# Stage ends without GpSimd's drain, and a reordered final norm, in an eight-core diffusion-step layer

**Trace summary.** One profiled execution on the slowest core, in us unless ns is written; L12 is line 12 of the kernel. 1 busy time (PEld: TensorE's weight loads), 2 busy tenths in 40 slices (PEclk: granted clock), 3 DMA queues, 4 the chain that ended last, 5 costly groups with the idle time before them and its releaser, 6 DMA issues. The chain is left out here.

```text
span 1032.8 us, 14956 instructions; the slowest of 8 cores (1022.4 to 1032.8 us)
## 1 busy us (share of the span) xinstructions
PE 907.9 (88%) x5761; PEld 796.4 (77%) x5765; DVE 540.8 (52%) x912; ACT 425.7 (41%) x853; POOL 207.8 (20%) x212
## 2 busy tenths in 40 slices
PE   4599999989989999999957887599669798999997
PEld 2278999968989999888845666478569697898885
DVE  2534367673023343201014785426665857999997
ACT  4353332322135544202113331334565447777674
POOL 0400000000000111101034562033224520111111
PEclk9799999989998999999989888858869989999998
DMA  8732554454465667514137601740045334676660
GB/s 268 254 122 89 168 165 123 150 190 160 139 217 155 206 214 227 164 51 128 41 85 214 184 1 29 213 146 1 1 145 187 123 123 163 202 230 231 219 242 24
DMA packets 63254, 154.77 MB, mean 150 GB/s; under 512 B 6032, under 2 KB 29728, under 8 KB 62496
## 3 DMA queue, kind: packets, MB, share of 16 engines
q1 hardware_dynamic: 57488, 132.91, 41.2%
q0 software_dynamic: 5696, 20.91, 5.2%
HBM read 133.50 MB, written 20.30 MB: 149 GB/s over the span
## 5 line engine op out<-in xcount | busy, mean ns | idle before, releaser
L992 DVE TENSOR_TENSOR wl<-raw,wh 128x1024 fp32r<-128x1024 f32 x58 | 70.9, 1225 | 188.9 <-ACT wh L876 188.7
L269 PE MATMUL acc<-uh,wh 128*128 128x274 f32 (+3 forms) x616 | 164.9, 322 | 2.4 <-issue 2.4
L269 PE MATMUL acc<-uh,wl 128*128 128x274 f32 (+3 forms) x616 | 162.9, 319 | 0.0
L269 PE MATMUL acc<-ul,wh 128*128 128x274 f32 (+3 forms) x616 | 162.6, 319 | 0.0
L269 PEld LDWEIGHTS acc<-uh,wh 128*128 128x128 f32 x616 | 115.1, 192 | 16.9 <-issue 16.8
L269 PEld LDWEIGHTS acc<-ul,wh 128*128 128x128 f32 x616 | 116.0, 191 | 0.0
L269 PEld LDWEIGHTS acc<-uh,wl 128*128 128x128 f32 x616 | 115.5, 191 | 0.0
L876 ACT ACTIVATE wh<-raw 128x1024 fp32r<-128x1024 f32 x58 | 61.4, 1060 | 113.1 <-DMA raw<-in_w_in_ch 105.2
L2580 PE MATMUL acc_o<-a_hi,wh_o 128*128 128x274 f32 x192 | 59.7, 311 | 13.1 <-DVE a_lo L2606 11.0
L3012 DVE SCALAR_TENSOR_TENSOR y<-gp,par,y 128x128 f32<-128x128 f32 (+1 forms) x176 | 66.9, 388 | 3.5 <-ACT gp L2904 1.7
L2580 PE MATMUL acc_o<-a_hi,wl_o 128*128 128x274 f32 x192 | 57.5, 300 | 0.0
(11 more groups left out here) (431 smaller groups left out, 1957.0 us busy)
## 6 DMA issues: line engine op xcount, KB each, us to landing
raw<-in_w_in_ch SPq DMA_DIRECT2D x53, 512.0 KB, 5.6
raw_u<-in_w_up SPq DMA_DIRECT2D x44, 512.0 KB, 4.8
raw<-in_w_ada SPq DMA_DIRECT2D x38, 512.0 KB, 6.5
raw<-in_w_o SPq DMA_DIRECT2D x24, 512.0 KB, 4.0
raw_d<-in_w_down SPq DMA_DIRECT2D x22, 512.0 KB, 4.8
scr_xbc<-branch POOLq DMA_DIRECT2D x10, 576.0 KB, 8.6
raw<-scr_xbc SPq DMA_DIRECT2D x9, 640.0 KB, 6.8
wa<-in_w_ada SPq DMA_DIRECT2D x10, 512.0 KB, 10.5
```

What stands on the lines that cost most here:

```text
L269: ins = pe.matmul(acc[:, bank, 0:n], w, act[:, kt, t0:t0 + n], start=(kt == 0 and s), stop=(last_k and e))
L992: dve.tensor_tensor(lo, w, hi.bitcast(F32), ALU.subtract).then_inc(lo_done, 1)
```

**Old kernel.**

- median of 3 runs: 1033.31 us
- the profiled execution's own time: 1034.57 us
- its span, slowest core (core 6): 1032.8 us
- spans of the eight cores: 1022.4 to 1032.8 us
- TensorE matmul busy: 907.9 us (88%)
- VectorE busy: 540.8 us (52%)
- ScalarE busy: 425.7 us (41%)
- GpSimd busy: 207.8 us (20%)
- busy in 521.30 to 529.76 us: TensorE, VectorE: 0.00, 0.00 us
- busy in the same stretch: ScalarE, GpSimd: 0.60, 0.54 us

**Reference program.**

```python
def rmsnorm(x, w):
    y = x * lax.rsqrt(jnp.mean(x * x, axis=-1, keepdims=True) + EPS)
    return y * w

def trunk_layer(h, mod, lp, states, on_grid):
    shift1, scale1, gate1, shift2, scale2, gate2 = jnp.split(mod, 6, axis=-1)
    u = rmsnorm(h, lp['norm_mix']) * (1.0 + scale1) + shift1
    mix, new_states = mixer(u, lp, ...)      # SSD and mLSTM, gated, w_out
    h = h + gate1 * mix
    u = rmsnorm(h, lp['norm_ffn']) * (1.0 + scale2) + shift2
    h = h + gate2 * conv_ffn(u, lp, on_grid) # (silu(conv(g)) * val) @ w_down
    return h, new_states

y_prompt, y_sample = rmsnorm(h_ctx, final_norm), rmsnorm(h_lat, final_norm)
```

**Change tried.** Every block is made with `no_gpsimd_drain=True`, and the barrier of `clear_sems` uses semaphores alone (`sem_only=True`). At the end of the feed-forward stage GpSimd's two multiplications by the norm weight and ScalarE's scaling of the second half are gone; VectorE multiplies `h_tok` by the inverse root and by the weight in one operation per half, and its work on the context is in another order.

```diff
 def clear_sems(nc, first=0):
     nc.clear_and_free_semaphores(OPEN[first:])
-    nc.all_engine_barrier()
+    nc.all_engine_barrier(sem_only=True)
     del OPEN[first:]
...
-        block = ctx.enter_context(nc.Block())
+        block = ctx.enter_context(nc.Block(no_gpsimd_drain=True))
...
         def _(sp):
-            for b, ready in enumerate((y_ready, t_scale)):
-                sp.wait_ge(ready, 1)
+            for b in range(2):
+                sp.wait_ge(y_ready, b + 1)
                 sp.dma_start(o["y"][:, b * 512:(b + 1) * 512], n_tok[:, b, :]).then_inc(o["stored"], 16)
...
         def _(act):
             act.activation(root_c[:, :], ss, ACT.Sqrt, bias=const(k, "eps"), scale=1.0 / D).then_inc(c_root, 1)
-            act.wait_ge(t_inverse, 1)
-            act.wait_ge(t_norm, 2)
-            act.activation(n_tok[:, 1, :], n_tok[:, 1, :], ACT.Copy, scale=root[:, :]).then_inc(t_scale, 1)
...
         def _(dve):
             link(dve.tensor_tensor(hc[:, :, :], c_sum, spread(k["mod"][:, 40:48, 0:1], cs), ALU.mult))
-            link(dve.tensor_tensor(hc[:, :, :], hc[:, :, :], h[:, :, WIN:M], ALU.add))
+            link.put(dve.tensor_tensor(hc[:, :, :], hc[:, :, :], h[:, :, WIN:M], ALU.add))
+            dve.wait_ge(t_square, 2)
+            dve.tensor_tensor(sums[:, 0:1], sums[:, 0:1], sums[:, 1:2], ALU.add).then_inc(s_added, 1)
+            link.sync()
             link(dve.tensor_tensor(sqc[:, :, :], hc[:, :, :], hc[:, :, :], ALU.mult))
             dve.tensor_reduce(sumc[:, :], sqc[:, :, :].rearrange("p i n -> p n i"), AX.X, ALU.add).then_inc(c_square, 1)
-            dve.wait_ge(t_square, 2)
-            dve.tensor_tensor(sums[:, 0:1], sums[:, 0:1], sums[:, 1:2], ALU.add).then_inc(s_added, 1)
+            dve.wait_ge(t_root, 1)
+            link.put(dve.reciprocal(root[:, :], root[:, :]))
             link(dve.tensor_tensor(hc[:, :, :], hc[:, :, :], spread(col(k, "final_norm", 0, KD).unsqueeze(2), cs),
                                    ALU.mult))
-            dve.wait_ge(t_root, 1)
-            dve.reciprocal(root[:, :], root[:, :]).then_inc(t_inverse, 1)
-            dve.wait_ge(t_inverse, 1)
-            dve.wait_ge(t_norm, 1)
-            dve.tensor_scalar(n_tok[:, 0, :], n_tok[:, 0, :], root[:, :], None, ALU.mult).then_inc(y_ready, 1)
+            dve.wait_ge(norm_in, 16)
+            dve.scalar_tensor_tensor(out=n_tok[:, 0, :], in0=h_tok[:, 0, :], scalar=root[:, :], in1=n_tok[:, 0, :],
+                                     op0=ALU.mult, op1=ALU.mult).then_inc(y_ready, 1)
             dve.wait_ge(c_root, 1)
-            link(dve.reciprocal(root_c[:, :], root_c[:, :]))
+            link.put(dve.reciprocal(root_c[:, :], root_c[:, :]))
+            dve.scalar_tensor_tensor(out=n_tok[:, 1, :], in0=h_tok[:, 1, :], scalar=root[:, :], in1=n_tok[:, 1, :],
+                                     op0=ALU.mult, op1=ALU.mult).then_inc(y_ready, 1)
+            link.sync()
             dve.tensor_tensor(hc[:, :, :], hc[:, :, :], spread(root_c[:, :].unsqueeze(1), cs), ALU.mult
                               ).then_inc(c_y, 1)
...
         def _(pool):
-            pool.wait_ge(norm_in, 16)
-            for b in range(2):
-                pool.wait_ge(t_ready, b + 1)
-                pool.tensor_tensor(n_tok[:, b, :], n_tok[:, b, :], h_tok[:, b, :], ALU.mult).then_inc(t_norm, 1)
-            pool.wait_ge(t_norm, 2)
+            pool.wait_ge(f_lo, FT)
```

More of the change, by code:

```diff
@@ L2737, in ffn @@
         (v_half, c_out, turned, held, norm_in, c_summed, c_square, c_ss, c_root, c_y, t_ready, t_square, s_added,
-         t_root, t_inverse, t_scale, t_norm, y_ready) = open_sems(
+         t_root, y_ready) = open_sems(
             nc, *["n3_" + n for n in (
                 "v_half", "c_out", "turned", "held", "norm_in", "c_summed", "c_square", "c_ss", "c_root", "c_y",
-                "t_ready", "t_square", "s_added", "t_root", "t_inverse", "t_scale", "t_norm", "y_ready")])
-        block = ctx.enter_context(nc.Block())
+                "t_ready", "t_square", "s_added", "t_root", "y_ready")])
+        block = ctx.enter_context(nc.Block(no_gpsimd_drain=True))
         LATENT, CONTEXT = slice(0, WIN), slice(WIN, M)
```

**Predicted.** TensorE bounds most of the kernel, but the change acts at stage ends, where every engine waits for the last. Sum: 5.8 + 0.2 + 0.4 = 6.4 us, from 1033.3 to 1026.9 us, range 1024.3 to 1030.6.

**Effect.** Run time went down by 0.6%.

| | before | after |
|---|---|---|
| median of 5 runs | 1033.31 us | 1026.91 us |
| ratio after to before, 95% interval | | 0.994 (0.9917 to 0.9962) |
| the profiled execution's own time | 1034.57 us | 1026.31 us |
| its span, slowest core | 1032.8 us (core 6) | 1024.5 us (core 7) |
| spans of the eight cores | 1022.4 to 1032.8 us | 1009.6 to 1024.5 us |

In each of these two profiles the idle time is the same on all eight cores to 0.01 us, so it may be compared across cores; spans may not, since they differ by some 10 to 15 us between cores. Averaged in this way the time went from 1032.24 to 1026.88 us, by 5.4 us, where the medians differ by 6.4.

A forecast was written before the change was run, and what follows sets the result against it.

The forecast's parts named there:

- The drain sets this seam, and 5.8 us go with it: End of the projections: GpSimd's drain alone holds TensorE; without it GpSimd signals at about 522.8 instead of 528.6, saving 5.8 us.
- The other seams give 0.2 us together: Other stage ends: they end with another engine or an awaited store, so they give some tenths, 0.2 us together.
- The next stage shifts as a whole: Stage after the projections: it issues its loads as TensorE frees buffers, so it was expected to shift as a whole.
- The end of the kernel gives 0.4 us: Kernel end: VectorE's addition comes 0.64 us sooner without GpSimd's work, against two three-operand operations; last store 0.4 us sooner.
- GpSimd might stay occupied whether drained or not: Projections' end: the store's software queue delays GpSimd's semaphore clearing just as long, giving 1034.0 us; slower was given 0.03.

**Why the prediction was right.**

The change made the kernel faster mainly because it took away one wait: GpSimd's drain at the end of the projections, which takes 6.35 us behind GpSimd's own last store and was the last thing that all engines waited for. With it left out there and nowhere else, TensorE's idle time fell from 8.48 to 2.48 us and the mean span of the eight cores by 6.1 us (standard error 1.2). With all of the change but this, the kernel took 0.999 times as long as before (0.9955 to 1.0025). The forecast was 1026.9 us and the measured median 1026.91; that they meet to 0.01 us is luck, as the steps show.

- **The drain sets this seam, and 5.8 us go with it.** Right, and a little more: the whole change takes 6.08 us (8.48 to 2.40), of which 0.08 us belong to the barrier by semaphores alone, since with only this drain kept the idle time was 8.40 us. The forecast let GpSimd signal only when its store was issued. It signals at once, some 0.6 us sooner than that, and its drain at the clearing of the semaphores gives 0.4 us of this back (544 ns instead of 163).
- **The other seams give 0.2 us together.** Too much: TensorE waits 1.71 us after the SSD scan both before and after, and its waits at all six other stage ends add up to 23.7 us before and 23.9 after, averaged over the cores. At the other stage ends GpSimd's drain was over before the last engine or SyncE's awaited store was, or took 41 or 47 ns, and only the 0.08 us above could be found.
- **The next stage shifts as a whole.** This step failed in part. It holds for most cores: the SSD states of the slowest profiled core took 36.2 us from barrier to barrier before and 36.5 us after. But the forecast put the clock at nothing. With the long wait, of 8.4 or 8.5 us, the granted clock was at half when TensorE began, on all 16 cores of two profiles, and was back at full 3 to 9 us later. With the short wait, of 2.4 or 2.5 us, it was at full when TensorE began, on all 40 cores of five profiles, and then fell to half for 3.4 to 10 us: on 19 cores within the first 2 us, on 21 after 4.8 to 6.0 us. With the short wait the stage took 38.3 to 40.9 us on 7 of the 40 cores and 37.1 us or less on the rest; with the long wait it took 35.1 to 37.1 us on all 16. The averages are 36.6 and 35.9 us, so some 0.7 us were given back. A core with such a long stage was the slowest of the eight in three of the five profiles. One of the five is a kernel with all its drains, in which SyncE issues the last two stores; the fall of the clock goes with the short wait there too.
- **The end of the kernel gives 0.4 us.** Mis-sized: 1.17 us (7.01 to 5.84 us from the first `h_tok` addition to the last store's issue). The forecast counted one addition slowed by GpSimd, and there were two; the addition to `hc` went from 1.26 to 0.31 us. With GpSimd given the same kind of load again in the changed kernel, the stretch was 6.75 us, so at least 0.91 of the 1.17 us are GpSimd's influence on VectorE; the load was lighter than the old one (1.04 us instead of 1.27 an operation), so what the new order and the new operations give or cost by themselves is open. The two slowed additions of the kernel before and the two of this run lost 0.64, 0.95, 0.41 and 0.72 us, each some 0.15 us less than what was left of GpSimd's operation when they began (0.79, 1.09, 0.55 and 0.87 us). The Trainium skill, GPSIMD Engine Reference, "8. Key points", says that GpSimd shares its SBUF interfaces with VectorE and contends with VectorE instructions that have two SBUF inputs. The trace agrees: both slowed additions have two such inputs, and were slow only while GpSimd worked; a multiplication with one input in PSUM that ran beside GpSimd for 0.45 us took 0.68 us, as it does without it.
- **GpSimd might stay occupied whether drained or not.** It did not. In the kernel after it signals the barrier at 521.6, just ahead of the record of its store's issue at 521.66, and its first multiplication of the next stage starts at 525.50, as soon as ScalarE's first copy is there (2.43 us after TensorE's start; before it was 3.51 us, at the lower clock).

So the seam and the end gave 6.08 + 1.17 = 7.25 us, where the forecast had 5.8 + 0.2 + 0.4 = 6.4. The mean span fell by 7.7 us (standard error about 1.1) when the change was measured again beside the kernel before. The slowest core gained less: 6.4 us in the medians and 5.4 us in the averages of the first measurement, 5.7 us in the averages of the second. The forecast's 6.4 us is therefore right in its main term, and met the median because two errors went opposite ways: the end was taken too small, and nothing was set aside for the slowest core's gaining less than the seam and the end give. The range, 1024.3 to 1030.6 us, holds the median.

What the drain waits for is shown in part. With GpSimd's last two stores issued by SyncE instead and all drains kept, the drain still took 6.19 us, but early and unseen, and TensorE's idle time fell to 2.35 to 2.39 us. So the drain follows GpSimd's own last store, not the end of the stage or other queues' transfers. It is not the transfer itself: a store of this kind landed 2.3 us after its issue. The Trainium skill, DMA: Bandwidth & Descriptors, "Anatomy of one DMA — SWDGE (gpsimd) path", gives about 2.0 us and the bytes over 436e3 per microsecond for such a transfer, which would be 2.6 us for 256 KB, an estimate by that page. The traces' 2.3 us are somewhat less, and by either figure the drain outlasts the transfer. What fills the remaining 4 us, no run here tells.

Only partly known is why the slowest core gains less than the mean. With the projections' drain alone left out the slowest core's time fell by 3.5 us in the average where the mean span fell by 6.1; with the stores moved to SyncE by 3.9 and 6.3; with the whole change by 5.7 and 7.7. The gaps of 2.6, 2.4 and 2.1 us have standard errors of 1.6, 0.9 and 1.1, so no single one is certain, but all point the same way. The longer SSD states on some cores are part of it. Another part shows in the mLSTM scan, which takes 76.7 to 88.3 us, at a mean granted clock of 0.81 on a short one and 0.69 on a long one. In the two profiles with the long wait 1 of 16 cores was under 80 us there and 4 were at 88 us or more; in the five with the short wait it was 17 and 6 of 40, and the average was 82.8 us instead of 85.5. A core at 88.0 to 88.3 us was found in every one of the seven and was the slowest in six. So with the short wait the cores spread more: shorter scans lower the mean and leave the slowest core where it was. In these profiles, then, part of the mean's gain came from the scan; in the averages over all executions the mean span fell by 6.1 and 6.3 us where only the seam had been shortened, by 6.0 and 6.1 us, and no such surplus shows beyond the error. Why the clock falls later after a short wait, and on some cores for longer, is open; that the fall goes with the length of the wait, whichever way it was shortened, is what the profiles show.

**What to carry to other kernels.**

Look in the records of the instruction queues for who ends a stage last: a drain behind a store that GpSimd itself issued took over 6 us here. It cost nothing when GpSimd's last store came 11 us before the end of the stage and SyncE issued the later ones, and SyncE's own drain took 83 ns. The other stage ends gave nothing that could be measured, since another engine or an awaited store came last there. When a pause of TensorE is shortened, look also at where the granted clock falls afterwards, and judge by all cores' spans, because the slowest of eight moves by chance as much as by such a change.

**What the runs showed of the hardware.**

GpSimd's drain right behind its own store lasted 6352 to 6354 ns on all eight cores of the kernel before, as constant as a fixed delay and far longer than the 2.3 us in which the store landed; where GpSimd had nothing under way the same drain took 41 or 47 ns. Behind arithmetic that was still running it took 1.8 to 3.2 us, of which 0.07 to 1.75 us came after the end of that operation.

One GpSimd operation over 128x512 stretched a VectorE addition of 128x144 from 0.31 to 1.26 us and one of 128x512 from 0.69 to 1.33 us: the smaller operation lost more, 0.95 against 0.64 us. It had started 0.18 us into GpSimd's operation, the larger one 0.48 us into it: each lost nearly what was left of GpSimd's operation (1.09 and 0.79 us), so the loss followed the overlap and not the size.

After a wait of 8.4 to 8.5 us the granted clock was at half (1.2 GHz) when TensorE began again, on 16 of 16 cores. After one of 2.4 or 2.5 us it was at full (2.4 GHz) on 40 of 40 cores, fell to half within the next 6 us, in the middle of the work, and stayed there for 3.4 to 10 us.
